# A decoder block's last projection: half of each low weight part formed by an accumulating transfer

**Profile.** The page is one execution under the profiler, slowest core; times in us unless marked ns, Lnnn a source line. Parts: engine busy times, 40 slices in busy tenths (PEclk is TensorE's granted clock), DMA queues, the critical chain, the costliest instruction groups (busy, mean ns, idle before and its releaser), DMA issues.

```text
span 1688.5 us, 19898 instructions
## 1 busy us (share of the span) xinstructions
PE 1675.3 (99%) x7524; PEld 1384.7 (82%) x7524; DVE 1442.3 (85%) x1270; ACT 917.1 (54%) x795; POOL 71.0 (4%) x66
## 2 busy tenths in 40 slices
PE   9999999999999999999999999999999999999997
PEld 8888888888888888888888887888888888888886
DVE  5988557688899998888987499999999999898987
ACT  6655444455545555555544456565656555655554
POOL 1000111300000000000000010000000000230000
PEclk9999999999999999999999999999999999999999
DMA  9455555556577555555556556555555556566653
GB/s 375 159 217 200 174 184 184 185 186 240 199 212 241 214 199 200 201 198 197 198 182 220 183 181 210 199 199 199 199 199 200 200 202 201 193 202 221 224 191 108
DMA packets 124496, 340.88 MB, mean 202 GB/s; under 512 B 7436, under 2 KB 7564, under 8 KB 123784
## 3 DMA queue, kind: packets, MB, share of 16 engines
q1 hardware_dynamic: 122592, 334.68, 57.9%
q10 hardware_dynamic: 1832, 5.22, 1.1%
HBM read 333.60 MB, written 2.10 MB: 199 GB/s over the span
## 4 chain that ended last, share of the span: by engine, by line
PE 92%; DVE 4%; issue 2%; ACTq 0%; DMA 0%; ACT 0%; POOL 0%; POOLq 0%; DVEq 0%
PE ps L1956 12%; PE ps L1957 12%; PE ps L1963 12%; PE ps L2259 8%; PE ps L2261 8%; PE ps L2265 8%; PE ps L2342 4%; PE ps L2343 4%; PE ps L2347 4%; PE ps L1884 4%; PE ps L1885 4%; PE ps L1893 4%; DVE w_lo L1140 1%; PE ps L1984 1%; PE ps L1985 1%
## 5 line engine op out<-in xcount | busy, mean ns | idle before, releaser
L1140 DVE TENSOR_TENSOR w_lo<-w_raw,w_hi 128x2048 fp32r<-128x2048 f32 x307 | 706.6, 2304 | 75.0 <-ACT w_hi L658 67.1
L658 ACT ACTIVATE w_hi<-w_raw 128x2048 fp32r<-128x2048 f32 (+1 forms) x311 | 588.2, 1896 | 327.1 <-issue 115.4
L1956 PE MATMUL ps<-w_hi,xT_hi 128*128 128x512 f32 x570 | 222.3, 390 | 0.5 <-DVE cb L1308 0.5
L1957 PE MATMUL ps<-w_hi,xT_lo 128*128 128x512 f32 x570 | 221.8, 389 | 0.0
L658 ACT ACTIVATE t_hi<-t_raw 128x1536 fp32r<-128x1536 f32 x55 | 81.9, 1489 | 127.2 <-PE ps L2265 87.1
L1963 PE MATMUL ps<-w_lo,xT_hi 128*128 128x512 f32 x570 | 150.5, 390 | 0.0
L2259 PE MATMUL ps<-w_hi,fT_hi 128*128 128x512 f32 x356 | 140.8, 396 | 1.8 <-DVE w_lo L1140 1.1
L2261 PE MATMUL ps<-w_hi,fT_lo 128*128 128x512 f32 x356 | 138.8, 390 | 0.0
L1956 PEld LDWEIGHTS ps<-w_hi,xT_hi 128*128 128x128 f32 x570 | 107.0, 188 | 23.3 <-DVE cb L1308 0.9
L1963 PEld LDWEIGHTS ps<-w_lo,xT_hi 128*128 128x128 f32 x570 | 106.8, 188 | 23.1 <-DVE w_lo L1140 0.8
L1957 PEld LDWEIGHTS ps<-w_hi,xT_lo 128*128 128x128 f32 x570 | 107.0, 188 | 22.1
(11 more groups left out here) (450 smaller groups left out, 3096.0 us busy)
## 6 DMA issues: line engine op xcount, KB each, us to landing
w_raw<-in_w_in SPq DMA_DIRECT2D x126, 1024.0 KB, 4.8
w_raw<-in_w_gate SPq DMA_DIRECT2D x88, 512.0 KB, 3.6
w_raw<-in_w_up SPq DMA_DIRECT2D x88, 512.0 KB, 4.4
w_raw<-in_w_down SPq DMA_DIRECT2D x44, 1024.0 KB, 5.1
w_raw<-in_w_branch_b SPq DMA_DIRECT2D x16, 1024.0 KB, 5.1
w_raw<-in_w_branch_a SPq DMA_DIRECT2D x16, 1024.0 KB, 5.1
w_raw<-in_w_out SPq DMA_DIRECT2D x16, 1024.0 KB, 5.2
late<-nat ACTq DMA_DIRECT2D x6, 448.0 KB
```

The lines of the kernel that those rows point to most:

```text
L658: copy = lambda o, i, **kw: nc.scalar.activation(o, i, ACT.Copy, **kw)
L1140: V.tensor_tensor(w_lo[:, chunk.split, :], w_raw[:, chunk.raw, :], w_hi[:, chunk.split, :].bitcast(F32), ALU.subtract).then_inc(lo_split, 1)
L1956: T.matmul(ps[:, banks[name], :], tile(0, t), moving(0, u), start=begins, stop=False)
L1957: last = T.matmul(ps[:, banks[name], :], tile(1, t), moving(0, u), start=False, stop=False)
```

**Starting point.**

| what | value |
|---|---|
| median time | 1690.7 us |
| profiled execution, its own span | 1688.5 us |
| TensorE matmul busy, whole span | 1675.3 us (99%) |
| VectorE busy | 1442.3 us (85%) |
| ScalarE busy | 917.1 us (54%) |
| GpSimd busy | 71.0 us (4%) |
| transfers, mean over the span | 202 GB/s |
| 1460 to 1570 us: TensorE, VectorE, ScalarE, GpSimd busy of 110 us | 110.00, 98.36, 63.67, 21.49 |
| 1460 to 1570 us: mean busy share of the 16 DMA engines, GB/s | 0.63, 203 |
| 1460 to 1570 us: granted TensorE clock | 1.00 |

**Task.**

```python
hf = rmsnorm(x, norm_ffn[l])
act = jax.nn.silu(hf @ w_gate) * (hf @ w_up)      # (256, 5632)
x = x + jnp.einsum('bsf,fd->bsd', act, w_down[l]) # w_down: (5632, 2048) float32
return rmsnorm(x, norm_final)
```

**Change tried.** For 41 of the 44 chunks (1 to 41) VectorE forms w_lo only for the first K row. For the second K row, ScalarE writes the negated w into the w_lo buffer as fp32r, -w_hi; GpSimd then issues a transfer of the same 512 KB of w from memory which adds onto it, so that the buffer holds w - w_hi. TensorE's low products are sorted so that those on the second K row come last, and wait for the transfer. A raw buffer is refilled only when its chunk has also been negated. GpSimd's block sums for a coming 21-matmul chunk, formerly all issued one after another, are placed between the transfers. The code for more block-sum tiles is added, but the set of 21-matmul chunks is the same.

```diff
+        def is_added(c):
+            return 1 <= c < 2 * DN - 2
+        def added_count(c):
+            return 16 * ((c + 1) // 2)
@@ SyncE: load of a weight chunk
                 sp.wait_ge(lo_split, chunk.count(1 - RAW_SLOTS))
+                if is_added(c - RAW_SLOTS):
+                    sp.wait_ge(lo_negated, c - RAW_SLOTS)
@@ GpSimd
-            for d in range(ND):
-                down_forms(d)
+            def low_added(c):
+                k, col = c % DN * 2, c // DN * 2 * COLS
+                pool.wait_ge(lo_negated, c)
+                nc.gpsimd.dma_start(w_lo[:, down_chunk(c).split, CH // 8:], w_down_k[:, k + 1, col:col + 2 * COLS],
+                                    accum_op=ALU.add).then_inc(lo_added[c % 2], 16)
+            down_forms(0)
+            for c in range(1, 2 * DN - 2):
+                if c + 2 in DOWN_S[1:]:
+                    down_forms(DOWN_S.index(c + 2))
+                low_added(c)
@@ ScalarE, down_split(c)
                     act.wait_ge(t_step, turns * T_STEPS + T_STEPS)
-                    act.wait_ge(lo_used, s_chunk_before(c).count(1))
+                    act.wait_ge(hi_used, s_chunk_before(c).count(1))
+                    act.wait_ge(t_lo_done, turns)
                     copy(t_hi[:], t_raw[:].rearrange("p u n -> p (u n)")).then_inc(t_hi_done, 1)
                 split(chunk)
                 stage(c)
+                if is_added(c):
+                    act.wait_ge(lo_used, chunk.count(1 - SPLIT_SLOTS))
+                    copy(w_lo[:, chunk.split, CH // 8:], w_raw[:, chunk.raw, CH // 8:], scale=-1.0).then_inc(lo_negated, 1)
@@ VectorE, down_split(c)
                     dve.wait_ge(t_hi_done, down_turns(c) + 1)
+                    dve.wait_ge(lo_used, s_chunk_before(c).count(1))
...
-                split(down_chunk(c))
+                chunk = down_chunk(c)
+                if not is_added(c):
+                    split(chunk)
+                    return
+                dve.wait_ge(hi_split, chunk.count(1))
+                dve.wait_ge(lo_used, chunk.count(1 - SPLIT_SLOTS))
+                V.tensor_tensor(w_lo[:, chunk.split, 0:CH // 8], w_raw[:, chunk.raw, 0:CH // 8],
+                                w_hi[:, chunk.split, 0:CH // 8].bitcast(F32), ALU.subtract).then_inc(lo_split, 1)
@@ TensorE, down(c)
                 pe.wait_ge(lo_split, chunk.count(1))
+                parts = sorted(parts, key=lambda part: part[2] in (2, 3))
                 for n, part in enumerate(parts):
                     name = part[0]
+                    if is_added(c) and n > 0 and part[2] in (2, 3) and parts[n - 1][2] not in (2, 3):
+                        pe.wait_ge(lo_added[c % 2], added_count(c))
```

More of the change, by code:

```diff
@@ L298, in hybrid_block, with down_forms_of @@
         ND = len(DOWN_S)
-        down_form_hi = at("down_form_hi", [P, 4 * ND, P], F32R, LATE_F + 4096)
-        down_form_lo = at("down_form_lo", [P, 4 * ND, P], F32R, LATE_F + AT + 4096)
+        ND_MAIN = min(ND, 6)
+        down_form_hi = at("down_form_hi", [P, 4 * ND_MAIN, P], F32R, LATE_F + 4096)
+        down_form_lo = at("down_form_lo", [P, 4 * ND_MAIN, P], F32R, LATE_F + AT + 4096)
+        down_more = [at(n, [P, 16, P], F32R, R1 + 4096 + 8192 * k) for k, n in enumerate(["down_more_hi", "down_more_lo"])]
+        def down_forms_of(part, d):
+            if d < ND_MAIN:
+                return (down_form_hi, down_form_lo)[part][:, 4 * d:4 * d + 4, :]
+            return down_more[part][:, 4 * (d - ND_MAIN):4 * (d - ND_MAIN) + 4, :]
         down_form_raw = at("down_form_raw", [P, 2, 4, P], F32, R1)
-        assert 4 * ND * P * 4 <= AT - 4096
+        assert 4 * ND_MAIN * P * 4 <= AT - 4096 and ND <= ND_MAIN + 4
         g_final = at("g_final", [P, D], F32, LATE)
@@ L377, in hybrid_block @@
         extra_out = sem("extra_out")
+        lo_negated, lo_added = sem("lo_negated"), [sem("lo_added0"), sem("lo_added1")]
         x_picked, x_form_step, x_form_hi_done, x_form_lo_done = (sem("x_picked"), sem("x_form_step"),
@@ L1068, in down_split @@
                         act.wait_ge(down_form_step, 3 * (d + 1))
-                        copy(down_form_hi[:, 4 * d:4 * d + 4, :], down_form_raw[:, d % 2]).then_inc(
-                            down_form_hi_done, 1)
+                        copy(down_forms_of(0, d), down_form_raw[:, d % 2]).then_inc(down_form_hi_done, 1)
                     act.wait_ge(t_step, turns * T_STEPS + T_STEPS)
-                    act.wait_ge(lo_used, s_chunk_before(c).count(1))
+                    act.wait_ge(hi_used, s_chunk_before(c).count(1))
+                    act.wait_ge(t_lo_done, turns)
                     copy(t_hi[:], t_raw[:].rearrange("p u n -> p (u n)")).then_inc(t_hi_done, 1)
@@ L1768, in down_split @@
                         dve.wait_ge(down_form_hi_done, d + 1)
-                        V.tensor_tensor(down_form_lo[:, 4 * d:4 * d + 4, :], down_form_raw[:, d % 2],
-                                        down_form_hi[:, 4 * d:4 * d + 4, :].bitcast(F32),
+                        V.tensor_tensor(down_forms_of(1, d), down_form_raw[:, d % 2], down_forms_of(0, d).bitcast(F32),
                                         ALU.subtract).then_inc(down_form_lo_done, 1)
                     dve.wait_ge(t_hi_done, down_turns(c) + 1)
+                    dve.wait_ge(lo_used, s_chunk_before(c).count(1))
                     V.tensor_tensor(t_lo[:], t_raw[:].rearrange("p u n -> p (u n)"), t_hi[:].bitcast(F32),
                                     ALU.subtract).then_inc(t_lo_done, 1)
-                split(down_chunk(c))
+                chunk = down_chunk(c)
[6 more added lines that the diff above has]
+                                w_hi[:, chunk.split, 0:CH // 8].bitcast(F32), ALU.subtract).then_inc(lo_split, 1)
             block_of = lambda t, r, n: t[:, r, n * COLS:(n + 1) * COLS]
@@ L2331, in tile @@
                         return (a_hi, a_lo)[part][:, c % 2, int(name[2]) - 1, r * P:(r + 1) * P]
-                    n = 4 * DOWN_S.index(c % DN) + ("D1", "S1", "S2", "S4").index(name)
-                    return (down_form_hi, down_form_lo)[part][:, n, :]
+                    n = ("D1", "S1", "S2", "S4").index(name)
+                    return down_forms_of(part, DOWN_S.index(c % DN))[:, n, :]
                 def moving(half, u):
```

**After the run.** New time over old: 1.0119, so slower.

The kernel after takes 1710.7 us (median; 1710.2 to 1712.1) against 1691.0 us before, measured beside it: a ratio of 1.0119 with a 95% interval of 1.0104 to 1.0133, so 1.2% or 19.7 us slower. The profiled span grew from 1688.5 to 1708.0 us, 19.5 us. VectorE did become lighter (1398.6 us busy against 1442.3 us), and it bought nothing.

The account below looks back on a forecast made before the run. The prediction took TensorE's unbroken chain of matmul groups in the last projection as the bound. The same number of matmuls and a transfer that just fits gave 1690.7 + 0 = about 1691 us, range 1689.8 to 1720 us.

Parts of the forecast that it names:

- likeliest case: Last projection: the accumulating transfer fits, barely, adding 0 to 1690.7 us, about 1691 us; chance of within 0.2%: 0.53.
- way to the other side: Last projection: accumulation lands after 9 us, TensorE waits about 1 us for 41 chunks, 1732 us; half, 1711; slower: chance 0.43.
- TensorE bounds the stage: Last projection: matmuls never wait, 5.44 or 4.99 us per chunk; halving VectorE's 2.37 us split is worth nothing.
- ScalarE pays about 1.0 us more per chunk: Last projection, negated copy: about 1.0 us more ScalarE time per chunk, from the slope between its 2048-column and shorter copies.
- The serial path: Last projection, per chunk: low products of two chunks ago to second-half low products, some 7 us from negated copy to landing.
- The transfer lands in 5 to 8 us: Accumulating 512 KB, last projection: 5 to 8 us, from plain loads plus dearer issue, destination read and neighbouring 1 MB load.

**Why the prediction's likeliest case was wrong.**

The measured 1710.7 us lies inside the range of 1689.8 to 1720 us, but the likeliest case, that the transfer just fits and the time stays at 1691 us, did not come true. What came near it was the stated way to the other side: the addition doubles the transfer's cost and TensorE waits, 1 us for each of 41 chunks (1732 us) or half of that (1711 us). That 1711 meets 1710.7 us is partly luck: the sum took a landing after 9 us and the same wait for every chunk, while the landing took 7.8 us in the median and 16 chunks waited, up to 3.0 us each.

- *TensorE bounds the stage, and a lighter VectorE is worth nothing there.* Right. With the accumulating transfer alone left out, and VectorE's halved split kept, the kernel took 1691.1 us, the time of before; low products had 0.1 us of idle ahead of them in both.
- *ScalarE pays about 1.0 us more per chunk.* Right: the negated copy took 1.045 us. By itself it cost nothing, as the same run shows, but it lies on the way to the transfer's start.
- *The serial path, from the low products of two chunks earlier to those of this chunk, leaves some 7 us from the negated copy to the landing.* Right within the reading: from the transfer's issue to the first use of its result the trace of the kernel after has 7.4 us in the median. Ahead of the issue lie 1.9 to 2.2 us for most chunks, in which ScalarE first copies the chunk's activations, then negates.
- *The transfer lands in 5 to 8 us, which barely fits.* This is the step that failed. The landing took 5.6 to 10.2 us, 7.8 us in the median, so that 16 of 41 chunks came late. The estimate was made from loads of the kernel before, 3.6 us for 512 KB and 5.1 us for 1 MB. It named the addition and the load beside it as reasons for more, but its middle of 6.5 us was too small for the two together. The addition: the same bytes copied without it landed in 6.6 us, and the kernel took 1695.8 us. The neighbour: with the raw loads beside it cut to an eighth, the addition landed in 5.9 us, and the kernel took 1691.3 us. Neither alone would have cost 20 us. The Trainium skill, in "DMA: Bandwidth & Descriptors", section "Issuing engines are not separate DMA queues", says that transfers started by different engines run on the same 16 engines and interleave. The trace agrees: the raw loads, whose queue was not touched, went from 5.1 to 8.1 us when GpSimd's transfers came beside them, and took 5.2 us with these left out.
- *Taking a median-like estimate against a limit.* A wait arises from a landing over its window, and a landing under it gains nothing. A forecast that "barely fits" should have been read as a loss with the upper part of its spread: of an estimate spread evenly over 5 to 8 us a third lies beyond 7 us, and 28 of the 41 measured landings did. They did not all come late, since a halt also puts off the next chunk's use: behind the longest halt the window was 11.8 us, and a landing of 9.0 us was in time.
- *The way to the other side: on engines at 0.63 the addition takes twice a plain load's time, and TensorE waits 1 us per chunk.* Its first half came true by the packets' time: the addition took 50.4% of the engines' 210 us (1470 to 1680 us) for 19.40 MB, 5.5 us per MB, against 49.1% for 39.05 MB of raw loads, 2.6 us per MB. The delay was 0.5 us per chunk, 19.7 us over 41.

The main cause of the 19.7 us is thus that the accumulating transfers start too late for the time that they take. The second half of a chunk's low part could not be begun before the low products of two chunks earlier were done, since it shares their buffer, and from its issue the accumulation, slowed by the addition and by the megabyte beside it, needed 7.8 us in the median where 7.4 us remained. TensorE's weight loads waited 19.8 us for it in all. It is shown from the side of the start too: with four buffers and the negation one chunk earlier, with the same transfers and the engines as full, the kernel took 1691.9 us (ratio to before 1.0008, 0.9999 to 1.0018), though the landing then took 8.5 us. The transfer engines' throughput was not the limit: they carried 302 to 314 GB/s in that kernel, against 270 to 286 GB/s in the slower one.

One part of the loss is small and not isolated by a run. TensorE was idle for 2.6 us, its longest halt, before 1476.8 us. From 1478 to 1481 us its granted clock was 0.50, the lower of its two levels (1.2 GHz), which brings the stretch 1470 to 1500 us to 0.94. Seven matmuls followed at steps of 0.43 us and one at 0.36 us instead of 0.23 us, so about 1.6 us. Their chain (start, us, what):

```profile
1476.77 1.27 PE ps L2387 x4
1478.04 0.43 PE ps L2382
1478.46 0.43 PE ps L2383
...
1481.03 0.36 PE ps L2383
...
1481.61 0.23 PE ps L2383
```

**What to carry to other kernels.**

Where a transfer takes over work from an engine that is not the limit, there is nothing to gain and a deadline to lose: compare the landing's slow tail, with its neighbours on the same engines, with the window from the buffer's release to the first use. Here two things bought the missed window back: more buffers with an earlier start (1691.9 us), and fewer bytes beside the transfer (1691.3 us). Only the first is open to the kernel, since the bytes are weights that it needs. A transfer share near 1.0 alone proves no limit: the kernel with the early start read 1.04 to 1.05 and lost nothing clear of noise. Look at whether the consumer is idle.

**What the runs showed of the hardware.**

- An accumulating transfer of 512 KB into on-chip memory keeps GpSimd 0.86 us at its issue; without the addition the same issue took 0.53 us.
- Time of the packets on the 16 engines per MB between 1470 and 1680 us: 2.6 us for the raw loads, 3.4 us for plain copies issued by GpSimd (32.3% of 210 us for 19.89 MB), 5.5 us for accumulating ones (5.98 us, 56.0% for 19.68 MB, with the loads beside them thinned out). The price of the addition is thus not one of contention with the raw loads.
- Nearly alone, the accumulation of 512 KB took 5.4 us at least. By the fit in the Trainium skill, "DMA: Bandwidth & Descriptors", section "Anatomy of one DMA — SWDGE (gpsimd) path", 2.0 us plus the bytes at 436 GB/s, a plain one would take about 3.2 us, an estimate; the fastest plain copy of GpSimd here took 3.8 us, beside the raw loads.
- The raw loads could slip from 5.1 to 10.9 us without a single wait of TensorE for them; four raw buffers lie ahead of their use.
